# The order of a kernel's five engines around the landing of an adaLN shift

**Profiler page.** How to read it: one execution, slowest core, us unless ns; L and a number is a source line. 1 busy time by engine, 2 the same in 40 slices (tenths; PEclk the granted TensorE clock), 3 DMA queues, 4 the chain that set the end, 5 groups by cost and what they waited for, 6 DMA issues and landing times.

```text
span 777.2 us, 15936 instructions; the slowest of 8 cores (772.9 to 777.2 us)
## 1 busy us (share of the span) xinstructions
PE 722.7 (93%) x5767; PEld 496.0 (64%) x5767; DVE 371.9 (48%) x804; ACT 267.4 (34%) x572; POOL 143.4 (18%) x155
## 2 busy tenths in 40 slices
PE   1568779999999998999999999999999999999996
PEld 0455358675757757774794684774874864865854
DVE  0131486766767666550644443444434543533523
ACT  3441613532424325350442251350440540531511
POOL 4230331346372632310010000000000000000000
PEclk9878779999999999999999999999999999999998
DMA  8999988796979927990121311302303301201001
GB/s 145 204 184 158 203 151 121 100 186 147 164 157 176 202 39 124 170 176 3 42 71 24 80 39 53 83 2 55 81 2 55 82 1 55 82 15 41 29 1 54
DMA packets 56049, 73.00 MB, mean 94 GB/s; under 512 B 14484, under 2 KB 43926, under 8 KB 55974
## 3 DMA queue, kind: packets, MB, share of 16 engines
q0 software_dynamic: 32320, 36.70, 33.8%
q1 hardware_dynamic: 23654, 35.30, 15.9%
HBM read 90.72 MB, written 14.86 MB: 136 GB/s over the span
## 4 chain that ended last, share of the span: by engine, by line
PE 86%; DVE 4%; DMA 3%; issue 3%; ACT 2%; DVEq 0%; POOL 0%; ACTq 0%; POOLq 0%; SPq 0%
PE ps L722 29%; PE ps L730 25%; PE ps L440 10%; PE ps L567 7%; PE ps L754 4%; DMA ada<-w_ada 2%; PE ps L491 2%; PE ps L471 2%; PE ps L459 1%; DMA X<-x_p 1%; PE ps L378 1%; DVE acc L1166 1%; PE ps L667 1%; DVE hb L1166 1%; PE ps L411 1%
## 5 line engine op out<-in xcount | busy, mean ns | idle before, releaser
L722 PE MATMUL ps<-hT,wff 128*128 128x256 bf16 (+1 forms) x2048 | 228.7, 273 | 3.0 <-DVE tmpy L1163 1.7
L722 PEld LDWEIGHTS ps<-hT,wff 128*128 128x128 bf16 x2048 | 199.8, 98 | 30.9 <-issue 3.8
L730 PE MATMUL ps<-wff,f1T 128*128 128x512 bf16 (+1 forms) x928 | 194.6, 372 | 0.0
L1788 POOL TENSOR_TENSOR stat<-stat,mhalf 128x1 f32<-128x1 f32 (+1 forms) x64 | 56.7, 888 | 557.8 <-DVE stat L1169 557.8
L1029 ACT ACTIVATE rr<-ps,bF 128x256 f32<-128x256 f32 x256 | 117.6, 472 | 110.3 <-PE ps L722 65.8
L730 PEld LDWEIGHTS ps<-wff,f1T 128*128 128x128 bf16 x928 | 90.8, 98 | 101.4
L1163 DVE TENSOR_TENSOR f1T<-rr 128x256 bf16<-128x256 f32 x256 | 106.8, 425 | 78.3 <-ACT rr L1029 77.2
L1163 DVE TENSOR_TENSOR tmpy<-ps,gt1B 128x512 f32<-128x512 f32 (+1 forms) x33 | 22.3, 675 | 129.6 <-PE ps L730 109.8
L1040 ACT ACTIVATE tmpA<-X 128x1024 f32<-128x1024 f32 x14 | 14.8, 1058 | 153.5 <-DVE X L1163 153.5
L1810 POOL TENSOR_TENSOR X<-tmpx,X 128x512 f32<-128x512 f32 x32 | 41.9, 1319 | 22.8 <-DVE tmpx L1163 22.8
L1166 DVE SCALAR_TENSOR_TENSOR hb<-X,stat,g1B 128x1024 bf16<-128x1024 f32 x28 | 38.3, 1383 | 1.6 <-POOL stat L1788 1.6
(11 more groups left out here) (199 smaller groups left out, 661.2 us busy)
## 6 DMA issues: line engine op xcount, KB each, us to landing
wff<-w_ff POOLq DMA_DIRECT2D x16, 1024.0 KB, 20.5
ada<-w_ada POOLq DMA_DIRECT2D x12, 1024.0 KB, 19.5
X<-x_p SPq DMA_DIRECT2D x16, 512.0 KB, 9.6
y_p<-X SPq DMA_DIRECT2D x14, 512.0 KB, 3.2
x_scr<-X SPq DMA_DIRECT2D x12, 512.0 KB, 7.1
X<-x_scr SPq DMA_DIRECT2D x12, 512.0 KB, 5.4
wout<-w_out POOLq DMA_DIRECT2D x2, 1024.0 KB, 14.5
win_u<-w_in POOLq DMA_DIRECT2D x2, 512.0 KB, 22.8
```

The source lines that it names most:

```text
L722: ins = eng.matmul(ps[:, 0:w], lhsT=wff1[p][:, k, o:o + 128], rhs=h[:, k, 0:w], start=(k == 0), stop=(k == 7))
L730: ins = eng.matmul(ps[:, 0:w], lhsT=f1T[:, k, rows(j)], rhs=wff2[:, k, lo:lo + w], start=(k == 0), stop=(k == 31))
L1788: return eng.tensor_tensor(out=out, in0=in_, in1=mhalf[:, 0:n], op=ALU.pow)
```

**Old kernel.**

| what | value |
|---|---|
| time, median of 3 runs | 780.17 us (778.71 to 780.32) |
| the profiled execution's own time | 778.76 us |
| span of its slowest core | 777.2 us |
| TensorE matmul busy | 722.7 us (93%) |
| TensorE weight load busy | 496.0 us (64%) |
| VectorE busy | 371.9 us (48%) |
| ScalarE busy | 267.4 us (34%) |
| GpSimd busy | 143.4 us (18%) |
| DMA | 73.00 MB in 56049 packets, mean 94 GB/s |
| last chain, TensorE | 86% |
| last chain, VectorE | 4% |
| last chain, DMA | 3% |

**Task.**

```python
mod = silu(c) @ w_ada + b_ada                       # six vectors of 1024 per sequence
sh1, sc1, gt1, sh2, sc2, gt2 = split(mod, 6)
h = rmsnorm(x, g_mix) * (1 + sc1) + sh1
u, v, bg, cg, hin = split(h @ w_in, 5)              # 512 columns each
u = gelu(u)
v = rmsnorm(gelu(v), g_v)                           # per head: 8 heads of 64
a = u * (tril(w_s) @ v + b_s)                       # per chunk of 128 rows, per head
b = bg * conv3(cg * hin)
x = x + gt1 * (concat(a, b) @ w_out)
f = square(relu((rmsnorm(x, g_ffn) * (1 + sc2) + sh2) @ w_ff1)) @ w_ff2
y = rmsnorm(x + gt2 * f, g_final)
```

**Modification.**

- TensorE opens v of tile 0 right after the spreads of the scale, ahead of the transposes of tile 2; v of tile 1 follows those, then part 0 of w_ada, u of tile 2, the turn of w_s, v of tile 2 and part 1 of w_ada; then the bias row of v, the bias columns of u, and the closing matmuls of all six halves.
- Part 3 of w_ada is multiplied before tile 1's first transposes, and u of tile 0 is finished before u of tile 1.
- The norm weights g_v are spread over 128 partitions by TensorE and ScalarE from the constants, in place of a DMA of 256 KB that repeats one row.
- w_s is loaded with 4 KB per partition (8 rows of one head), turned by TensorE without the mask and put in order by ScalarE's copy; GpSimd masks the bf16 result, after it has issued ada 4 and ada 5.
- ScalarE does both halves of v of a tile, then u of that tile, and C of tile 0 after u of tile 0. VectorE does the small bias pieces of b_s before the means of tile 1 and the column bias of C ahead of the norm of v of tile 0.
- The loads of x: tile 2 after the bias pieces, tiles 3 and 4 after B (before: 3 after h, 4 after B). GpSimd issues h before the row statistics of tile 2.

```diff
@@ -180,7 +180,7 @@
...
     vn, vn_off = many("vn", 2, DA, BF16)
-    xn = [[at("xn%d%d" % (i, j), (vn_off, wout_off)[i] + 4096 * j, D, F32) for j in range(2)] for i in range(2)]
+    xn = [[at("xn%d%d" % (i, j), (vn_off, wout_off + 8192)[i] + 4096 * j, D, F32) for j in range(2)] for i in range(2)]
     uT, _ = many("uT", 2, 4 * TILE, BF16)
@@ -235,10 +235,10 @@
...
     st88 = sqv[0:88, 0:128]
-    wst = at("wst", bT_off, 1024, F32).rearrange("p (h s) -> p h s", h=8)
+    wst = at("wst", bT_off, 1024, F32).rearrange("p (r s) -> p r s", r=8)
     col = at("col", aT_off, 512, F32)
-    cols = [col, at("col2", bT_off, 512, F32)]
-    col4 = [t.rearrange("p (c t) -> p c t", c=4) for t in cols]
+    col4 = {q: t.rearrange("p (c t) -> p c t", c=4) for q, t in
+            (("gv", col), (2, col), (3, tmpx[1]), (4, col), (5, at("col5", bT_off, 512, F32)))}
     hst = sw[4][:, 0:8]
@@ -317,7 +317,7 @@
...
     bsrow_in, sc2w_in, sc2b_in, wst_in = flag("bsrow_in"), flag("sc2w_in"), flag("sc2b_in"), flag("wst_in")
-    gvB_in, gfB_in, xS_in, scS_in = flag("gvB_in"), flag("gfB_in"), flag("xS_in"), flag("scS_in")
+    gfB_in, xS_in, scS_in = flag("gfB_in"), flag("xS_in"), flag("scS_in")
     indK_in, bsK_in = flag("indK_in"), flag("bsK_in")
@@ -397,7 +397,7 @@
...
             for c in range(4):
-                ins = eng.matmul(ps[:, c * 128:(c + 1) * 128], lhsT=col4[q == 5][:, c, :], rhs=identf, start=True, stop=True)
+                ins = eng.matmul(ps[:, c * 128:(c + 1) * 128], lhsT=col4[q][:, c, :], rhs=identf, start=True, stop=True)
             ins.then_inc(*ps_col.up(q))
@@ -545,7 +545,7 @@
...
             eng.matmul(ps, lhsT=indK[0:34, :], rhs=bsK[0:34, :], start=True, stop=False, skip_group_check=True)
-            pe.wait_ge(wmT_done, 1)
+            pe.wait_ge(made, "tril")
             pe.wait_ge(vn_done, (i, j))
@@ -573,9 +573,9 @@
...
                 pe.wait_ge(*before)
-                pe.wait_ge(made, "tril")
-                for hh in range(4):
-                    ins = eng.transpose(ps[:, hh * 128:(hh + 1) * 128], wst[:, half * 4 + hh, :], identf)
+                pe.wait_ge(wst_in, 0)
+                for r in range(4):
+                    ins = eng.transpose(ps[:, r * 128:(r + 1) * 128], wst[:, half * 4 + r, :], identf)
                 ins.then_inc(*ps_set.up(("wst", half)))
@@ -760,39 +760,37 @@
...
         banks.ring, banks.i = [0, 1], 0
+        spread_cols("gv")
         ada_cols(2)
...
         first_transposes(0, 1)
+        ada_cols(3)
         first_transposes(1, 0)
-        ada_cols(3)
+        u_part(0, 1)
+        first_transposes(1, 1)
         u_part(1, 0)
-        first_transposes(1, 1)
-        u_part(0, 1)
         u_part(1, 1)
...
         spread_cols(3)
+        v_open(0, 0)
+        v_open(0, 1)
         a_transposes(2, 0)
         a_transposes(2, 1)
-        v_open(0, 0)
-        v_open(0, 1)
+        v_open(1, 0)
+        v_open(1, 1)
+        ada_cols(0)
         u_part(2, 0)
         u_part(2, 1)
-        v_open(1, 0)
-        v_open(1, 1)
         spatial_setup()
-        ada_cols(0)
+        v_open(2, 0)
         ada_cols(1)
+        v_open(2, 1)
+        bias_row_of_v()
         bias_cols("u")
-        bias_row_of_v()
-        v_close(0, 0)
-        v_close(0, 1)
-        v_close(1, 0)
-        v_close(1, 1)
-        v_open(2, 0)
-        v_close(2, 0)
-        v_open(2, 1)
-        v_close(2, 1)
+        for i in range(3):
+            v_close(i, 0)
+            v_close(i, 1)
         banks.ring, banks.i = [0, 1, 2, 5], 0
@@ -933,9 +931,9 @@
...
         def spread_rows(q):
-            dst = g1B if q < 4 else gt1B
+            dst = gvB if q == "gv" else (g1B if q < 4 else gt1B)[:, q % 2 * 512:q % 2 * 512 + 512]
             act.wait_ge(ps_col, q)
-            eng.activation(out=dst[:, q % 2 * 512:q % 2 * 512 + 512], in_=home["col", q], func=AF.Copy).then_inc(*g1_done.up(q))
+            eng.activation(out=dst, in_=home["col", q], func=AF.Copy).then_inc(*g1_done.up(q))
@@ -957,9 +955,8 @@
...
             act.wait_ge(ps_set, ("wst", half))
-            act.wait_ge(gvB_in, 0)
-            eng.activation(out=wmT[:, half * 4:half * 4 + 4, :], in_=home["wst", half].rearrange("p (h t) -> p h t", h=4),
-                           func=AF.Copy).then_inc(*wmT_done.up(half))
+            eng.activation(out=wmT.rearrange("p h (t r) -> p r (h t)", r=8)[:, half * 4:half * 4 + 4, :],
+                           in_=home["wst", half].rearrange("p (r t) -> p r t", r=4), func=AF.Copy).then_inc(*wmT_done.up(half))
@@ -1057,6 +1054,7 @@
...
         scale_x(0, 1)
+        spread_rows("gv")
         first_h(0, 0)
@@ -1064,9 +1062,9 @@
...
         first_h(1, 0)
-        first_h(1, 1)
         for half in range(2):
             u_raw(0, half)
+        first_h(1, 1)
         for half in range(2):
@@ -1080,12 +1078,13 @@
...
         for i in range(3):
-            for j in range(2):
-                v(i, j)
-                u(i, 2 * j)
-                u(i, 2 * j + 1)
-        for c in range(4):
-            c_of(0, c)
+            v(i, 0)
+            v(i, 1)
+            for c in range(4):
+                u(i, c)
+            if i == 0:
+                for c in range(4):
+                    c_of(0, c)
         for c in range(4):
@@ -1206,11 +1205,15 @@
...
         def spread_cols(q):
-            hf = q % 2
-            dve.wait_ge(mod_done, q)
-            if q in (3, 4):
-                dve.wait_ge(ps_col, q - 1)
-            eng.tensor_copy(out=col4[q == 5], in_=modT[q // 2][:, hf * 4:hf * 4 + 4, 16:17].broadcast_to([128, 4, 128])).then_inc(*col_done.up(q))
+            if q == "gv":
+                dve.wait_ge(set_done, "cst")
+                src = cst[:, C_GV:C_GV + 4].unsqueeze(2)
+            else:
+                dve.wait_ge(mod_done, q)
+                src = modT[q // 2][:, q % 2 * 4:q % 2 * 4 + 4, 16:17]
+            if q in (2, 4):
+                dve.wait_ge(ps_col, {2: "gv", 4: 2}[q])
+            eng.tensor_copy(out=col4[q], in_=src.broadcast_to([128, 4, 128])).then_inc(*col_done.up(q))
@@ -1246,7 +1249,7 @@
...
             dve.wait_ge(vn_done, ("x", i, j))
-            dve.wait_ge(gvB_in, 0)
+            dve.wait_ge(g1_done, "gv")
             if i:
@@ -1527,26 +1530,11 @@
...
         eng.tensor_copy(out=cst, in_=home["cst"][:, 0:88]).then_inc(*set_done.up("cst"))
+        spread_cols("gv")
         row_mean("A", 0, 0)
...
         first_h(0, 0)
-        row_mean("A", 1, 0)
-        row_mean("A", 1, 1)
-        eng.memset(blk, 0.0).then_inc(*set_done.up("blk0"))
-        dve.wait_ge(set_done, "blk0")
-        eng.memset(blk[0:64, 0:1], 1.0).then_inc(*set_done.up("blk1"))
-        eng.memset(blk[64:128, 1:2], 1.0).then_inc(*set_done.up("blk"))
-        ada_cols(3)
-        first_h(0, 1)
-        first_h(1, 0)
-        first_h(1, 1)
-        spread_cols(2)
-        spread_cols(3)
-        row_mean("A", 2, 0)
-        row_mean("A", 2, 1)
-        a_normed(2, 0)
-        a_normed(2, 1)
         dve.wait_ge(made, "ind2")
@@ -1559,22 +1547,38 @@
...
         eng.tensor_copy(out=bslo[0:2, :], in_=bstmp[0:2, :]).then_inc(*set_done.up("bslo"))
-        dve.wait_ge(ps_set, "scw")
-        eng.tensor_copy(out=scw, in_=home["scw"][:, 0:8]).then_inc(*set_done.up("scw"))
+        row_mean("A", 1, 0)
+        row_mean("A", 1, 1)
+        ada_cols(3)
+        first_h(0, 1)
+        spread_cols(2)
+        spread_cols(3)
+        first_h(1, 0)
+        first_h(1, 1)
+        eng.memset(blk, 0.0).then_inc(*set_done.up("blk0"))
+        dve.wait_ge(set_done, "blk0")
+        eng.memset(blk[0:64, 0:1], 1.0).then_inc(*set_done.up("blk1"))
+        eng.memset(blk[64:128, 1:2], 1.0).then_inc(*set_done.up("blk"))
+        row_mean("A", 2, 0)
+        row_mean("A", 2, 1)
+        a_normed(2, 0)
+        a_normed(2, 1)
         ada_cols(0)
...
         shift(shT, slice(0, 4), (32, 0), 32)
+        dve.wait_ge(ps_set, "scw")
+        eng.tensor_copy(out=scw, in_=home["scw"][:, 0:8]).then_inc(*set_done.up("scw"))
         ada_cols(1)
...
         shift(shT, slice(4, 8), (32, 1), 32)
+        bias_row_of_v()
         bias_cols("u")
-        bias_row_of_v()
         v_mean(0, 0)
         v_mean(0, 1)
+        bias_cols("C")
         v_normed(0, 0)
         v_normed(0, 1)
-        bias_cols("C")
         v_mean(1, 0)
@@ -1865,15 +1869,15 @@
...
         load_win("C")
+        load_win("h")
         row_rs("A", 2, 0)
         row_rs("A", 2, 1)
-        load_win("h")
         load_win("B")
-        pool.wait_ge(wst_in, 0)
-        eng.affine_select(out=wst, in_=wst, compare_op=ALU.is_ge, fill=0.0, base=0, pattern=[[0, 8], [-1, 128]],
-                          channel_multiplier=1).then_inc(*made.up("tril"))
         ada(4)
         ada(5)
+        pool.wait_ge(wmT_done, 1)
+        eng.affine_select(out=wmT, in_=wmT, compare_op=ALU.is_ge, fill=0.0, base=0, pattern=[[0, 8], [1, 128]],
+                          channel_multiplier=-1).then_inc(*made.up("tril"))
         for i in range(3):
```

(20 more changed lines are left out.)

**Predicted.** In the first 115 us TensorE was taken as the chain's engine, though waiting for others, and as full afterwards. Gains of together 11 us, less 2 us, gave 780.2 - 9 = 771.2 us, 8 times in 10 within 766.5 to 776.5 us.

**Effect.** Change in run time: -1.2%.

| what | before | after |
|---|---|---|
| time, median of 4 runs each | 779.44 us (777.54 to 780.32) | 770.58 us (767.83 to 771.17) |
| the profiled execution's own time | 778.76 us | 771.12 us |
| span of its slowest core | 777.2 us (core 5) | 769.6 us (core 6) |
| TensorE matmul busy | 722.7 us (93%) | 721.7 us (94%) |
| VectorE busy | 371.9 us | 371.0 us |

After to before is 0.9883 (95% interval 0.9851 to 0.9915): 1.2% faster, 8.9 us between the medians, 9.1 us by the ratio (0.0117 times 779.4 us). A few executions of some kernels fell into a second, slower state of the chip; all times, ratios and traces here are of the others. TensorE does the same work as before (ScalarE does 4.8 us more); what went is waiting.

A forecast was written before the change was run, and what follows sets the result against it.

The forecast's parts named there:

- v of tile 0 in TensorE's gap ahead of tile 2's transposes: TensorE idle 6.9 us between 45 and 57 us: v of tile 0 runs there and fills about 5 us.
- Part 3 of w_ada ahead of tile 1's transposes: TensorE's earlier wait of 2.6 us for tile 1's scaled h: multiplying part 3 first saves about 2 us.
- v of tile 2 and the bias columns of u cover the making of the bias row: TensorE idle 3.0 us between 72 and 81 us: this work fills it, about 2 us gained.
- Granted clock: Closing matmuls, 72 to 89 us, clock 0.57 and 0.63: with fewer gaps before them, about 2 us back.
- VectorE's busy block from 96 us on only moves earlier: From 96 to 113.5 us VectorE is busy 15.6 of 17.5 us; the block was to move earlier only.
- 2 us off for the landing of B: B's weights must still land, DMA saturated until then, lighter traffic helping only a little: 2 us taken off the gain.
- What is gained by 115 us reaches the end: After 115 us TensorE is full, so the gain should reach the end: 9 us.
- The way to the slower side: b_s pieces on VectorE delay tile 1's means, bias row stays put: about 2 us added, 782 us; slower, chance 0.06.

**Why the prediction was right, and which terms were not.**

The forecast was 771.2 us; measured were 770.58 us. The main cause is as forecast, with a second one that was not: TensorE's waits ahead of the shift's bias row were filled with work that stood behind it, which closes v 5.6 us earlier (73.2 against 78.8 us in the medians of the cores); and the way from there to the turn of the sample rows behind b of tile 0 fell from 33.0 to 30.0 us. This second gain needs two things at once, v of tile 2 ahead of the row and the new order on ScalarE and VectorE: with v of tile 2 put back alone the way took 33.4 us, with that order put back alone 33.0 us. Together 8.6 of the 8.9 us. TensorE's new order alone, put on the kernel before with two small moves on VectorE that it needs, gained 3.7 us (ratio 0.9953), its closing 4.4 us earlier and the way behind it unchanged at 32.8 us: so it is a cause by itself, but not the whole. The parts lean on each other: putting back v of tile 0, v of tile 2, the front (part 3 of w_ada and what follows it) or the order behind the row, one at a time, cost 4.9, 6.1, 3.9 and 3.6 us, 18.5 us in sum for a gain of 9.1. Each of these is good to about 3 us only, but at the start of v of tile 3 the same four kernels are 3.8, 3.5, 3.5 and 1.2 us later, 12.0 us in sum for 8.8. The smaller parts (the pieces of b_s earlier on VectorE, the order of the loads of x and h, the mask on GpSimd) were not tried apart.

Step by step:

- **v of tile 0 in TensorE's gap ahead of tile 2's transposes, about 5 us: right.** Put back alone it cost 4.9 us, with a wait of 5.3 us for tile 2's rows (6.2 us in the kernel before).
- **Part 3 of w_ada ahead of tile 1's transposes, about 2 us: mis-sized.** The front put back alone cost 3.9 us. Read was one wait of 2.6 us; but the front also feeds the scale's spread and the statistics of tile 2, which start 6.2 us later without it.
- **v of tile 2 and the bias columns of u cover the making of the bias row, about 2 us: mis-sized.** v of tile 2 behind the row cost 6.1 us. The idle time between 72 and 81 us was only part: with v of tile 2 late, TensorE waited 1.5 and 1.4 us more, and the row's eight matmuls took 3.57 instead of 1.90 us. Yet v was closed no later (72.4 against 73.2 us); what was lost lies behind, where the late matmuls stood in front of C of tile 0. Of the 6.1 us, 2.6 us show at the turn of the sample rows, 3.5 us at v of tile 3, and 1.5 us more fall far behind, where the granted clock was 0.76 for some 7 us on seven of eight cores (on two in the changed kernel).
- **Granted clock, about 2 us back: half right.** The bias row went from 3.60 us at a clock of 0.50 to 1.90 us at 1.00. But from 81 to 113.5 us the clock is 0.76 to 0.80 in the changed kernel, behind a wait of 3.9 us, and C and h of tile 0 take 4.94 and 6.24 us where they took 3.65 and 5.05. By these rows (1.70 us less, 2.48 us more) nothing is left of the 2 us.
- **VectorE's busy block from 96 us on only moves earlier: near right, but the sum stopped there.** From its start, the first gated product of tile 0, to the turn of the sample rows it took 17.2 us before and 18.4 us after. Put at nothing was the way ahead of it, from the closing of v to that gated product: it fell from 15.8 to 11.7 us, because TensorE comes to C of tile 0 2.2 us behind the closing instead of 9.3 us, and ScalarE copies C out behind u of tile 0 instead of behind all of v and u. With ScalarE's and VectorE's old order alone put back TensorE waited 3.4 us for that copy, and the whole way took 33.0 us again. The time was 3.6 us longer by the ratios, part of it by a granted clock of 0.76 far behind on six cores.
- **2 us off for the landing of B: wrong in its cause.** B landed at 78.8 us (46.9 + 31.9), against 89.4 us on the same core before (GpSimd issued it 6.5 us earlier); TensorE first used it at 94.1 us, so nothing waited for it and even the old landing would have done. Other new waits stand there: 3.4 us for the weights of v, from which the last chain now starts, 2.6 us behind ScalarE's copy of w_s, and 3.9 us for the gated product of tile 0, which VectorE reaches only after the means of tile 1.
- **What is gained by 115 us reaches the end: right.** 8.6 us at the end of b of tile 0, 8.8 us at v of tile 3, 8.9 us in the time.
- **The way to the slower side did not come.** The pieces of b_s on VectorE end at 24.8 us, when ScalarE has just begun the squares of tile 1, and part 1 of w_ada was multiplied at 67.0 us without a wait.

So the mechanism was right in the main, but that the total came within 1 us was luck: two terms taken too small and one left out stood against the new waits and the clock. That the order was the main reason, and not the lighter DMA traffic of g_v and w_s, is shown by these two loads: with g_v by DMA and w_s in 512 B rows again the kernel took 772.82 us (ratio 0.9916, 0.9896 to 0.9935), an interval that overlaps the changed kernel's, and v of tile 3 started no later (130.1 against 130.4 us).

VectorE's first gated product of tile 0 in the kernel before (start, length, instructions, idle time ahead):

```profile
95.86 1.29 DVE L1163 TENSOR_TENSOR aT<-ps,uT 128x512 bf16<-128x512 f32 x2 [4.29 <-PE ps L552]
```

Its timeline in the changed kernel shows the same step, and the wait that is left:

```profile
82.53 0.69 DVE L1242 TENSOR_REDUCE stat<-sqv 128x8 f32<-128x512 f32 x1 [1.24 <-ACT sqv L989]
...
83.79 0.69 DVE L1242 TENSOR_REDUCE stat<-tmpx 128x8 f32<-128x512 f32 x1 [0.30 <-ACT tmpx L989]
...
84.76 1.29 DVE L1162 TENSOR_TENSOR aT<-ps,uT 128x512 bf16<-128x512 f32 x2
```

The spatial products of tile 0 start on TensorE at 80.5 us and end by 81.9 us; VectorE takes them at 84.8 us, because its order has the means of tile 1 first and those wait for ScalarE. TensorE stands 3.9 us for it. What this wait costs at the end was not tried.

**What to carry to other kernels.**

Where an operand is late, list what else TensorE could do at each wait and look at when its inputs land: work that stood 10 us behind its landed weights cost 4.9 us here when it was put back, and work that stood in front of the next step cost 6.1 us. Do not add up idle times as if they were independent: a filled wait shows the next one, so judge a reordering as a whole and expect single parts, put back alone, to cost more than their share. And when one engine's work moves earlier, read the order of the engines that take its results: the last third of this gain (3.0 of 8.6 us) did not come without a new order there, and the next wait is theirs too. Last, look at the granted clock of each core before a time is put down to an edit: with v of tile 2 put back, and with ScalarE's and VectorE's order put back, 1.5 us of the loss lay in one stretch of 7 us far behind the edit.

**What the runs showed of the hardware.**

ScalarE's copy of w_s got four times longer by the order in which it writes. Instructions on the tile, changed kernel first, then with the loads put back (duration in ns min/median/max):

```profile
L958 ACT ACTIVATE wmT<-ps x2: 2425/2604/2783, 60.9 to 62.8; 128x512 bf16<-128x512 f32 x2
```

```profile
L957 ACT ACTIVATE wmT<-ps x2: 592/598/605, 67.0 to 67.4; 128x512 bf16<-128x512 f32 x2
```

The element count, types and source are the same; in the first the bf16 results are written 16 bytes apart, in the second side by side: 2604 against 598 ns. TensorE's wait of 2.6 us behind the copy hangs on it: with the fast copy it was 0.8 us. The Trainium skill, in "SBUF — State Buffer", section "Door 1: The DMA port swizzle (why `[64,N]` ≈ `[32,N]`)", says that this memory has lines of 16 bytes and that every access which moves to a new line pays a penalty. The two rows agree with it in direction, since each element of the slow copy falls into a line of its own; no run here varied the step.
